# Residual put into PSUM ahead of the products that end each norm's sums, two evacuation banks in place of three, and Silu's table behind the square root

## The edit

The residual of the second half of the columns is scaled and written into bank 2 by a new step, "own", after the sixth value tile of the third kind; an opening matmul has begun the accumulation in that bank at the start, and the output product adds onto it. The first half is added after its product as before, but the sum stays in PSUM. For the second norm the same is done with the second half, in quarters, in the two banks of the output product, and the last down products add onto it. Statistics and normalisation read PSUM. Bank 2 is held for this, so the evacuated tiles go round banks 0 and 1; the gate and up products alternate between the bank of the last value tile and the bank of the weighted sums. Silu's table is loaded behind the first square root, no longer behind the third quarter's copy. The filling matmuls are 40 and 42, from 44 and 56.

```diff
-WARM_START, WARM_LN, WARM_TURNS = 44, 56, (10, 0, 0, 0)
+WARM_START, WARM_LN, WARM_TURNS = 40, 42, (10, 0, 0, 0)
...
+            if kind == 2 and t == 5:
+                s.append(("own",))
...
-BANK.update({t: (n + 1) % 3 for n, t in enumerate(t for t in TASKS if t not in BANK)})
-
-O_BANKS = [b for b in range(3) if b != BANK["v", 2, ST - 1]]
+BANK.update({t: (n + 1) % 2 for n, t in enumerate(t for t in TASKS if t not in BANK)})
+
+SUM_BANK = 2
+LAST_V_BANK = BANK["v", 2, ST - 1]
+O_BANKS = [1 - LAST_V_BANK, SUM_BANK]
...
+        def gu_bank(g):
+            return PV_BANK if g % 2 else LAST_V_BANK
...
                     act.activation(std[:, 0:1], mv[:, 1:2], ACT.Sqrt, bias=eps_t[:, 0:1]).then_inc(ln_std, 1)
+                    if n == 0:
+
+                        act.activation(table_t[:, :], eps_t[:, :], ACT.Silu)
...
-                    if part == 2:
-
-                        act.activation(table_t[:, :], eps_t[:, :], ACT.Silu)
...
-            def added(cols, bank):
-
-                dve.scalar_tensor_tensor(out=y[:, cols], in0=y[:, cols], scalar=ALPHA, in1=bank, op0=ALU.mult,
+            def added(cols, bank, into):
+
+                dve.scalar_tensor_tensor(out=into, in0=y[:, cols], scalar=ALPHA, in1=bank, op0=ALU.mult,
                                          op1=ALU.add).then_inc(y_added, 1)
 
-            def sums(banks, ready):
-
-                dve.wait_ge(own_loaded, 16)
-                dve.wait_ge(rows_loaded[0], 32)
-                for half in range(2):
-                    cols = slice(half * HALF, (half + 1) * HALF)
-                    dve.wait_ge(done, ready[half])
-                    added(cols, ps[:, banks[half], :])
-                    dve.wait_ge(y_added, half + 1)
-                    op = dve.bn_stats(stats[:, half, :], y[:, cols])
-                chain(op)
-                dve.bn_aggr(mv[:, :], stats[:, 0:2, :]).then_inc(ln_stats, 1)
-
-            def normalised(n, cols, first):
-
-                g, b = ln_rows[:, 2 * n, cols], ln_rows[:, 2 * n + 1, cols]
+            def normalised(n, cols, sums, first):
+
+                def shaped(t):
+                    return t.rearrange("p (a n) -> p a n", n=GW) if len(sums.shape) == 3 else t
+
+                g, b = shaped(ln_rows[:, 2 * n, cols]), shaped(ln_rows[:, 2 * n + 1, cols])
                 centred[0] += 1
                 dve.wait_ge(ln_stats, n + 1)
-                dve.scalar_tensor_tensor(out=y[:, cols], in0=y[:, cols], scalar=mv[:, 0:1], in1=g,
+                dve.scalar_tensor_tensor(out=sums, in0=sums, scalar=mv[:, 0:1], in1=g,
                                          op0=ALU.subtract, op1=ALU.mult).then_inc(y_centred, 1)
                 if first:
                     dve.wait_ge(ln_std, n + 1)
                     chain(dve.reciprocal(std[:, 1:2], std[:, 0:1]))
                 dve.wait_ge(y_centred, centred[0])
-                dve.scalar_tensor_tensor(out=y[:, cols], in0=y[:, cols], scalar=std[:, 1:2], in1=b,
+                dve.scalar_tensor_tensor(out=shaped(y[:, cols]), in0=sums, scalar=std[:, 1:2], in1=b,
                                          op0=ALU.mult, op1=ALU.add).then_inc(ln_done, 1)
...
+                elif what == "own":
+
+                    dve.wait_ge(own_loaded, 16)
+                    dve.wait_ge(sum_opened, 1)
+                    dve.tensor_scalar(ps[:, SUM_BANK, :], y[:, HALF:D], ALPHA, None, ALU.mult).then_inc(own_put, 1)
+
                 elif what == "ln1":
-                    sums(O_BANKS, [DONE["o", KC - 2], DONE["o", KC - 1]])
+                    dve.wait_ge(rows_loaded[0], 32)
+                    dve.wait_ge(done, DONE["o", KC - 2])
+                    added(slice(0, HALF), ps[:, O_BANKS[0], :], ps[:, O_BANKS[0], :])
+                    dve.wait_ge(y_added, 1)
+                    dve.bn_stats(stats[:, 0, :], ps[:, O_BANKS[0], :])
+                    dve.wait_ge(done, DONE["o", KC - 1])
+                    chain(dve.bn_stats(stats[:, 1, :], ps[:, SUM_BANK, :]))
+                    dve.bn_aggr(mv[:, :], stats[:, 0:2, :]).then_inc(ln_stats, 1)
 
                 elif what == "x1":
                     part = a[0]
-                    normalised(0, slice(part * GW, (part + 1) * GW), part == 0)
+                    normalised(0, slice(part * GW, (part + 1) * GW),
+                               ps[:, O_BANKS[part // 2], part % 2 * GW:(part % 2 + 1) * GW], part == 0)
...
                     dve.wait_ge(done, DONE["down", LAST_DOWN - 1])
-                    added(slice(HALF, D), ps[:, Y_BANK + 1, :])
+                    dve.wait_ge(sum_opened, 3)
+                    for quarter in range(2):
+                        cols = slice(quarter * GW, (quarter + 1) * GW)
+                        added(slice(HALF + quarter * GW, HALF + (quarter + 1) * GW), ps[:, Y_BANK + 1, cols],
+                              ps[:, O_BANKS[quarter], 0:GW])
 
                 elif what == "ln2":
                     dve.wait_ge(done, DONE["end", 0])
-                    added(slice(0, HALF), ps[:, Y_BANK, :])
+                    added(slice(0, HALF), ps[:, Y_BANK, :], ps[:, Y_BANK, :])
                     dve.wait_ge(y_added, 4)
-                    dve.bn_stats(stats[:, 0, :], y[:, 0:HALF])
+                    dve.bn_stats(stats[:, 0, :], ps[:, Y_BANK, :])
                     for quarter in range(2):
-                        cols = slice(HALF + quarter * GW, HALF + (quarter + 1) * GW)
                         dve.wait_ge(done, DONE["end", 1 + quarter])
-                        dve.tensor_tensor(y[:, cols], y[:, cols], ps[:, 2 * quarter, 0:GW], ALU.add)\
-                           .then_inc(y_added, 1)
-                        dve.wait_ge(y_added, 5 + quarter)
-                        op = dve.bn_stats(stats[:, 1 + quarter, :], y[:, cols])
+                        op = dve.bn_stats(stats[:, 1 + quarter, :], ps[:, O_BANKS[quarter], 0:GW])
                     chain(op)
                     dve.bn_aggr(mv[:, :], stats[:, 0:3, :]).then_inc(ln_stats, 1)
-                    for half in range(2):
-                        normalised(1, slice(half * HALF, (half + 1) * HALF), half == 0)
+                    normalised(1, slice(0, HALF), ps[:, Y_BANK, :], True)
+                    normalised(1, slice(HALF, D), ps[:, O_BANKS[0]:SUM_BANK + 1:SUM_BANK - O_BANKS[0], 0:GW], False)
...
+            def opened(sums):
+
+                n = sums.shape[-1] // P
+                pe.matmul(sums, ident_bf[:, :], ident_bf[:, :].unsqueeze(1).broadcast_to([P, n, P]), start=True,
+                          stop=False).then_inc(sum_opened, 1)
+
             def keep_warm(n, bank):
 
                 for _ in range(n):
 
             pe.wait_ge(consts_ready, 6)
             keep_warm(WARM_START, Z_BANK)
+            opened(ps[:, SUM_BANK, :])
...
+                    elif st == ("o", 0, 1):
+                        pe.wait_ge(own_put, 1)
...
-                                         chunk(weight("wo", m), nh, HALF), m == 0, m == KC - 1)
+                                         chunk(weight("wo", m), nh, HALF), m == nh == 0, m == KC - 1)
...
+                    if part % 2:
+                        opened(ps[:, O_BANKS[part // 2], 0:GW])
...
-                    elif part == 0 and g >= 3:
-                        pe.wait_ge(h_done, g - 2)
+                    elif part == 0 and g >= 2:
+                        pe.wait_ge(h_done, g - 1)
...
-                            op = product(ps[:, 2 * (piece - 1), 0:GW], h, chunk(w, 1 + piece, GW),
-                                         c == LAST_DOWN, c == 2 * GROUPS - 1)
+                            if c == LAST_DOWN:
+
+                                pe.wait_ge(y_added, 1 + piece)
+                            op = product(ps[:, O_BANKS[piece - 1], 0:GW], h, chunk(w, 1 + piece, GW),
```

More of the change, by code:

```diff
@@ L281, in plan @@
         if at >= 0 and u[:2] != ("wv", 0):
-            while steps[min(at + 1, len(steps) - 1)][0] in ("evac", "qrow", "silu", "mix", "mixsplit", "scan", "convsplit", "cum", "norm"):
+            while steps[min(at + 1, len(steps) - 1)][0] in ("evac", "qrow", "silu", "mix", "mixsplit", "scan", "convsplit", "cum", "norm", "own"):
                 at += 1
@@ L507, in layer @@
         ht_turned, ht_hi_done, ht_lo_done = sem("ht_turned"), sem("ht_hi_done"), sem("ht_lo_done")
+        sum_opened, own_put = sem("sum_opened"), sem("own_put")
         stored, dve_step = sem("stored"), sem("dve_step")
@@ L914, in _ @@
                         act.wait_ge(h_done, g - 1)
-                    act.activation(silu_t[:, g % 2, :], ps[:, g % 3, 0:GW], ACT.Silu).then_inc(silu_done, 1)
+                    act.activation(silu_t[:, g % 2, :], ps[:, gu_bank(g), 0:GW], ACT.Silu).then_inc(silu_done, 1)
                 elif what == "ht":
@@ L1145, in _ @@
                         dve.wait_ge(ht_turned, g - 1)
-                    dve.tensor_tensor(h_t[:, g % 2, :], ps[:, g % 3, GW:2 * GW], silu_t[:, g % 2, :], ALU.mult)\
```

(15 more changed lines are left out.)

## What the kernel has to compute

```python
def layer_norm(x, g, b):
    mu = jnp.mean(x, axis=-1, keepdims=True)
    var = jnp.mean(jnp.square(x - mu), axis=-1, keepdims=True)
    return (x - mu) * lax.rsqrt(var + LN_EPS) * g + b

def reference(x, ...):          # x (1, 1024, 1024); DEPTH = 1; alpha = 2 ** 0.25
    # x @ w_in -> queries, keys, values of three kinds (stick-breaking, dilated
    # windows, forgetting), 4 heads of 64 each, and a gated convolution of
    # 256 channels; their outputs are concatenated and multiplied by w_out
    mix = hybrid_mixer(x, w_in, f_bias, conv_w, w_out, rel_bias)
    x = layer_norm(alpha * x + mix, ln1_g, ln1_b)
    ffn = (jax.nn.silu(x @ w_gate) * (x @ w_up)) @ w_down       # d_ff = 2816
    return layer_norm(alpha * x + ffn, ln2_g, ln2_b)
```

## Where the time went without the edit

| | |
|---|---|
| time of the profiled execution | 317.72 us |
| its span, slowest core | 315.9 us (8 cores: 314.7 to 315.9) |
| TensorE matmul busy | 305.8 us, 97% |
| VectorE, ScalarE, GpSimd busy | 195.7, 189.0, 128.7 us |
| TensorE's waits listed over the span | 2.6 us for ident_bf, 0.7 us for a lower part of x_t |
| chain that ended last | TensorE 94%, DMA 3%, VectorE 2% |
| HBM traffic | 201 GB/s over the span |
| granted TensorE clock, all cores | 0.993 to 0.998 |

### Its profile

One profiled execution on the slowest core, in us unless ns is written; L12 is line 12 of the kernel. 1 busy time (PEld: TensorE's weight loads), 2 busy tenths in 40 slices (PEclk: granted clock), 3 DMA queues, 4 the chain that ended last, 5 costly groups with the idle time before them and its releaser, 6 DMA issues.

```text
span 315.9 us, 5162 instructions; the slowest of 8 cores (314.7 to 315.9 us)
## 1 busy us (share of the span) xinstructions
PE 305.8 (97%) x1890; PEld 267.9 (85%) x1890; DVE 195.7 (62%) x298; ACT 189.0 (60%) x282; POOL 128.7 (41%) x88
## 2 busy tenths in 40 slices
PE   6999999999999999999999999999999999999991
PEld 6778999998899999889889999888888888888881
DVE  2583556443656453225556337576999988888775
ACT  4564866545636823547455647636987777877630
POOL 4866822638567578663603996940000000000000
PEclk9999999999999999999999999999999999999998
DMA  7998850041873651944234698999999999999401
GB/s 170 314 337 263 250 136 3 1 133 35 193 187 115 127 80 35 240 161 138 99 95 169 172 285 251 305 300 325 313 320 324 342 337 352 297 315 350 146 1 66
DMA packets 18770, 63.85 MB, mean 202 GB/s; under 512 B 2480, under 2 KB 2480, under 8 KB 18744
## 3 DMA queue, kind: packets, MB, share of 16 engines
q1 hardware_dynamic: 18744, 63.51, 66.4%
HBM read 62.94 MB, written 0.56 MB: 201 GB/s over the span
## 4 chain that ended last, share of the span: by engine, by line
PE 94%; DMA 3%; DVE 2%; SPq 1%; issue 0%; ACT 0%; DVEq 0%
PE ps L1182 26%; PE ps L1184 25%; PE ps L1183 25%; PE ps L1369 4%; PE ps L1352 3%; DMA x_raw<-xt 3%; PE ps L1204 3%; PE ps L1320 2%; PE ps L1321 2%; PE ps L1226 1%; PE ps L1203 1%; SPq L642 1%; PE ps L1439 1%; DVE y L972 0%; DVE y L966 0%; PE ps L1404 0%
## 5 line engine op out<-in xcount | busy, mean ns | idle before, releaser
L744 POOL TENSOR_TENSOR w_lo<-raw,w_hi 128x1024 fp32r<-128x1024 f32 (+1 forms) x23 | 55.1, 2410 | 29.1 <-ACT w_hi L790 29.1
L1182 PE MATMUL ps<-w_hi,x_t 128*128 128x256 f32 (+1 forms) x216 | 61.3, 284 | 0.0
L1184 PE MATMUL ps<-w_hi,x_t 128*128 128x256 f32 (+1 forms) x216 | 60.7, 281 | 0.0
L1183 PE MATMUL ps<-w_lo,x_t 128*128 128x256 f32 (+1 forms) x216 | 60.5, 280 | 0.0
L1182 PEld LDWEIGHTS ps<-w_hi,x_t 128*128 128x128 f32 x216 | 40.8, 189 | 0.2
L1183 PEld LDWEIGHTS ps<-w_lo,x_t 128*128 128x128 f32 x216 | 40.8, 189 | 0.2
L1184 PEld LDWEIGHTS ps<-w_hi,x_t 128*128 128x128 f32 x216 | 40.7, 188 | 0.0
L1182 PE MATMUL ps<-x_t,w_hi 128*128 128x512 f32 x96 | 39.4, 411 | 0.7 <-DVE x_t L982 0.7
L1184 PE MATMUL ps<-x_t,w_lo 128*128 128x512 f32 x96 | 37.8, 394 | 0.0
L1183 PE MATMUL ps<-x_t,w_hi 128*128 128x512 f32 x96 | 37.7, 393 | 0.0
L790 ACT ACTIVATE w_hi<-raw 128x1024 fp32r<-128x1024 f32 (+1 forms) x30 | 31.1, 1054 | 10.2 <-PE ps L1184 5.7
(11 more groups left out here) (157 smaller groups left out, 713.9 us busy)
## 6 DMA issues: line engine op xcount, KB each, us to landing
raw<-w_gu SPq DMA_DIRECT2D x15, 512.0 KB, 10.7
raw_late<-w_gu SPq DMA_DIRECT2D x11, 512.0 KB, 7.4
raw<-w_feat SPq DMA_DIRECT2D x10, 512.0 KB, 5.3
raw_last<-w_gu SPq DMA_DIRECT2D x9, 512.0 KB, 9.3
raw_more<-w_gu SPq DMA_DIRECT2D x9, 512.0 KB, 13.2
raw<-w_out SPq DMA_DIRECT2D x8, 512.0 KB, 4.0
raw_late<-w_down SPq DMA_DIRECT2D x8, 512.0 KB, 11.4
raw<-w_q SPq DMA_DIRECT2D x6, 512.0 KB, 6.6
```

The costliest lines, as they stand in the source:

```text
L744: pool.tensor_tensor(lo, raw, hi.bitcast(F32), ALU.subtract).then_inc(lo_pool, 1)
L1182: pe.matmul(dst, w[0], v[0], start=first, stop=False)
L1183: pe.matmul(dst, w[0], v[1], start=False, stop=False)
L1184: return pe.matmul(dst, w[1], v[0], start=False, stop=last)
```

## On the chip

Slower: a run takes 4.1% more time than it did.

The changed kernel is slower: 330.8 to 331.2 us in three runs, against 317.7 to 318.2 us for the kernel before, a ratio of 1.041 (95% interval 1.0394 to 1.0426). Runs in which the cores of one die were held at a lower clock from end to end are left out on both sides. The profiled execution took 330.88 us, its slowest core 329.1 us (before: 317.72 and 315.9 us).

The account below looks back on a forecast made before the run. TensorE was taken to bound the kernel, busy for 305.8 of 315.9 us. The terms were 317.7 + 10.2 (bank waits) - 1.3 (norms) = 326.6 us; it predicted 326.5 us, range 322.5 to 331.

Parts of the forecast that it names:

- the norms: Both norms: adds taken off the chains and sums read from PSUM, less an opening matmul, save 1.3 us.
- Which products would wait, and how long: Evacuation banks, two in place of three: products wait for their bank's earlier tile to be evacuated, 10.2 us in all.
- the seventh value tile: Value products: it began near 53.75 us, its bank would be free at 54.56 us, a wait of 0.8 us.
- The rival: VectorE and ScalarE get ahead of a delayed TensorE, two waits remain (5.2 us), 321 us; within 2% had chance 0.12.
- The wait for the first query: Second value tile, sharing bank 0 with the first query, waits 2.85 us for its lower half's evacuation.
- The query products: Second and third kinds: each query product waits 2.4 us for the bank of the key half just ended.
- the two adds: Adds behind the last output product (0.67 us) and last down product (0.42 us) leave their chains.
- The 0.3 us: At the norms: sums read from PSUM may save some 0.3 us more.
- The step that failed: TensorE's stalls: a clock that falls in one would add to the sum; no size given.

## Looking back

### Why the direction was right and the time 4 us too low

**The main cause.** The rotation of evacuation banks over two banks in place of three costs the whole 13 us: put into the kernel before by itself, it gave 331.95 us, from 317.84 us, with the same six waits as the full change, in which TensorE stands before a bank that VectorE has not emptied yet, 9.5 us as listed. With three banks again and all the rest of the change kept, the kernel took 317.56 us. The 13 us are 10.9 us of waits and 2.9 to 3.1 us of fallen clock that the waits brought about, less the 1.0 us that the norms gave back.

**Which products would wait, and how long.** The prediction took each product's start, looked up the tile before it in its new bank, and read the end of that tile's evacuation from the trace of before. It named six waits: the second value tile for the first query (2.85 us), two query products for the key half just ended (2.4 us each), two key halves for the convolution's h (0.85 us each), and the seventh value tile (0.8 us). Listed in the trace were 2.7, 2.3 and 2.3, 0.8 and 0.8, and 0.7 us, and no seventh. This step held, because TensorE had been busy for 305.8 of 315.9 us and so had nowhere to take a wait in. The rival, that VectorE and ScalarE would get ahead of a delayed TensorE and only two waits would be left, fell: all stayed.

The listed waits add up to 9.5 us, but they cost more. A listed wait runs from the modelled end of the matmul before it: ahead of the second value tile that matmul is 0.38 us long, while in the kernel before the next one started 0.14 us behind its start. With the three long waits filled by small matmuls, so that the clock didn't fall, the six waits made the kernel 10.9 to 11.0 us longer, against the 10.2 us of the forecast. The wait for the first query alone came out as forecast (2.9 us, by a kernel with that wait only, on its cores without a fall). The query products were dearer: around the third kind's query, on a core whose clock didn't fall there, the transposes ahead of it were 9.4 us late (125.81 to 135.24 us) and those behind it 12.0 us (135.58 to 147.58), which is 2.6 us, for 2.4 us forecast and 2.3 us listed.

**The norms.** Taking the two adds off the chains was forecast to save 1.1 us and reading sums from PSUM another 0.3 us, less 0.1 us for an opening matmul. Measured are 0.55 us at the first norm and 0.44 us at the second, 1.0 us in place of 1.3 us, and the full change is 1.1 us faster than the rotation alone. The 0.3 us had no row behind it and was wrong: normalising 512 columns in PSUM took 0.76 us, and 0.75 us in SBUF before. Why opening matmuls are there follows from the Trainium skill, "PSUM — Partial Sum Buffer", section "The four PSUM rules": VectorE's writes neither set nor clear the bits by which a matmul adds or overwrites, so a matmul has to have set them before the residual is added onto. No run here leaves the opening out, so none shows it.

**The step that failed.** The prediction said that a clock that falls in a stall would add to its sum, gave it no price, and left it out: the term stood at nothing. Yet the trace of before held a hint. At the end of that kernel, where TensorE has nothing left to do, core 4's granted clock was still 1.00 more than 4 us after the start of the last product (308.85 us, to the window of 313 to 314 us), as if short waits were harmless. But core 6's last product started at 307.64 us, and its clock fell between 310 and 311 us (columns: window, its us, TensorE busy us and instructions, granted clock, DMA share, GB/s):

```profile
309.00:310.00 1.00, 0.00 (x0) 1.00 0.00 0
310.00:311.00 1.00, 0.00 (x0) 0.68 0.00 0
311.00:312.00 1.00, 0.00 (x0) 0.50 0.36 143
```

So one execution already had cores whose clock fell after less than 3 us without work and others that held it for over 4 us. In the changed kernel the clock fell to half at waits listed as 2.3 to 2.7 us. A core that met one fall lost 1.6 us by it, and one that met two lost 2.9 to 3.1 us. In the profiled execution three cores met one and five met two, at different waits, and the time is that of the slowest of eight. (The slowest there, 329.1 us, had one fall and a start 2.0 us late; the five with two took 328.1 to 328.7 us. In the other two runs the slowest core's mean clock, 0.985, is that of the cores with two.) Filling the three long waits with small matmuls left the waits in place, kept the clock at 1.00 in all their windows, and brought 330.9 us down to 328.0 us.

That 2.9 us is the larger part of the 4.3 us by which the forecast of 326.6 us was too low. Of the other 1.4 us, some 0.7 us is that the waits cost 10.9 us and not 10.2, 0.3 us is the smaller gain in the norms, and 0.2 us is the kernel before, whose runs had a median of 317.87 us and not 317.7. Some 0.2 us is left. That 330.9 us still lies inside the stated range of 322.5 to 331 us was luck: no term had been worked out for the clock, and one of the three runs, 331.15 us, lies outside.

**One wait by itself.** With only the second value tile's wait in the kernel before, the time was 322.88 us, 4.9 us more. The wait alone cost 2.9 us, which all eight cores paid. One fall of the clock added 1.3 to 1.6 us on five cores, a double one 2.7 us on one, and two cores had none. The core with the double fall set the time. So a wait's cost is not its length alone, and it differs from core to core.

### What to carry to other kernels

Before a buffer is taken out of a rotation, list for each product which tile it now follows in its buffer and when that tile was emptied: on an engine that is busy throughout, every such wait is paid in full, and a saving of 1 us in a serial stretch doesn't pay for a bank held through the rest of the kernel. On TensorE, price a wait as long as those of 2.3 to 2.7 us here with the clock as well, by the worst of all cores and not the mean one, and where the wait can't be removed try small matmuls in it.

### What the runs showed of the hardware that was not expected

Equal waits don't have equal effects. In one execution of the full change, with waits equal to a tenth of a microsecond on all cores, seven of eight fell to half clock at the wait of 2.7 us, four and two at the two waits of 2.3 us, and none at the three waits of 0.7 to 0.8 us.

The granted clock in the windows does not show everything at the start. On the slowest core of the changed kernel the first products ran 0.43 us apart, and from 12.00 us on 0.23 us apart, while all windows up to 34 us say 1.00:

```profile
6.87 0.63 PE L1238 MATMUL ps<-ident_bf 128*128 128x512 bf16 x1
8.08 0.76 PE L1194 MATMUL ps<-x_t,w_hi 128*128 128x512 f32 x1 [0.58 <-DVE x_t L980]
8.65 0.63 PE L1195 MATMUL ps<-x_t,w_hi 128*128 128x512 f32 x1
9.07 0.63 PE L1196 MATMUL ps<-x_t,w_lo 128*128 128x512 f32 x1
...
11.63 0.53 PE L1196 MATMUL ps<-x_t,w_lo 128*128 128x512 f32 x1
12.00 0.39 PE L1194 MATMUL ps<-x_t,w_hi 128*128 128x512 f32 x1
12.23 0.39 PE L1195 MATMUL ps<-x_t,w_hi 128*128 128x512 f32 x1
```

Nine products 0.2 us late each are 1.8 us, and this core reached the transposes of its first query 2.0 us later than in the kernel before (37.69 against 35.69 us). It had only one later fall of the clock, so it ended within 1 us of the cores with two. Whether the four filling matmuls fewer at the start have a part in it was not tried.
